# More held chunks at two stage ends, end statistics on GpSimd, and grouped output transfers in an encoder block

**Profile.** The page is one execution under the profiler, slowest core; times in us unless marked ns, Lnnn a source line. Parts: engine busy times, 40 slices in busy tenths (PEclk is TensorE's granted clock), DMA queues, the critical chain, the costliest instruction groups (busy, mean ns, idle before and its releaser), DMA issues.

```text
span 2605.9 us, 38186 instructions; the slowest of 8 cores (2601.9 to 2605.9 us)
## 1 busy us (share of the span) xinstructions
PE 2508.5 (96%) x14754; PEld 1408.2 (54%) x14754; DVE 1022.3 (39%) x1488; ACT 429.6 (16%) x771; POOL 304.4 (12%) x572
## 2 busy tenths in 40 slices
PE   1899999999999999999999999999999999999997
PEld 0566666666666666577544444444444444444445
DVE  5467545444455446647732224611021010210126
ACT  3422000000000013523511111500000000000013
POOL 1220211111111111000110100000000000000002
PEclk9999999999999999999999999999999999999998
DMA  9999998999998995743384553354444444444436
GB/s 232 161 165 207 188 172 144 155 158 160 163 153 141 167 156 115 150 93 66 75 187 81 90 100 57 65 97 81 74 80 73 81 73 74 81 75 73 67 61 166
DMA packets 104321, 310.07 MB, mean 119 GB/s; under 512 B 12240, under 2 KB 26960, under 8 KB 104016
## 3 DMA queue, kind: packets, MB, share of 16 engines
q0 software_dynamic: 79024, 260.12, 61.5%
q1 hardware_dynamic: 25120, 47.50, 5.7%
HBM read 546.09 MB, written 16.78 MB: 216 GB/s over the span
## 4 chain that ended last, share of the span: by engine, by line
PE 90%; DMA 4%; DVE 2%; ACT 2%; issue 1%; DVEq 0%; POOL 0%; SPq 0%; ACTq 0%; POOLq 0%
PE ps L275 90%; DMA ring<-w_head 2%; ACT nT L285 2%; DMA hT<-xT 1%; DVE U L289 1%; DMA ring<-w_out 1%; DVE rs L306 1%; DVE hT L300 0%; ACT L285 0%; DVE hT L289 0%; ACT rs L285 0%; POOL ring L322 0%; DVEq L1088 0%; SPq L337 0%; ACTq L1088 0%
## 5 line engine op out<-in xcount | busy, mean ns | idle before, releaser
L275 PE MATMUL ps<-nT,ring 128*128 128x352 bf16 (+3 forms) x9344 | 1652.6, 339 | 17.4 <-ACT nT L285 9.7
L275 PEld LDWEIGHTS ps<-nT,ring 128*128 128x128 bf16 x9344 | 912.8, 98 | 743.6 <-issue 30.5
L275 PE MATMUL ps<-U,ring 128*128 128x352 bf16 (+3 forms) x4480 | 800.7, 340 | 3.2 <-DMA ring<-w_out 3.2
L275 PEld LDWEIGHTS ps<-U,ring 128*128 128x128 bf16 x4480 | 437.1, 98 | 356.1 <-issue 4.8
L285 ACT ACTIVATE tmp<-ps 128x512 f32<-128x512 f32 (+1 forms) x268 | 142.6, 534 | 1709.4 <-PE ps L275 1674.4
L289 DVE TENSOR_TENSOR U<-tmp,ps 128x352 bf16<-128x352 f32 (+1 forms) x190 | 113.1, 597 | 771.9 <-PE ps L275 760.8
L300 DVE SCALAR_TENSOR_TENSOR hT<-ps,ghT,hT 128x352 f32<-128x352 f32 (+3 forms) x288 | 183.0, 636 | 367.3 <-PE ps L275 367.2
L385 DVE SCALAR_TENSOR_TENSOR ring<-ring,rs 128x2048 bf16<-128x2048 bf16 x112 | 253.0, 2285 | 12.2 <-DMA ring<-w_adaD 12.2
L322 POOL DMA_DIRECT2D ring<-w_in x212 | 112.5, 532 | 1195.4 <-PE ps L275 1178.4
L322 POOL DMA_DIRECT2D ring<-w_out x118 | 62.4, 530 | 563.4 <-PE ps L275 554.5
L285 ACT ACTIVATE nT<-hT 128x512 bf16<-128x512 f32 (+4 forms) x138 | 79.3, 583 | 201.6 <-DVE hT L300 190.5
(11 more groups left out here) (65 smaller groups left out, 570.1 us busy)
## 6 DMA issues: line engine op xcount, KB each, us to landing
ring<-w_in POOLq DMA_DIRECT2D x212, 512.0 KB, 6.6
ring<-w_adaD POOLq DMA_DIRECT2D x112, 512.0 KB, 10.9
ring<-w_out POOLq DMA_DIRECT2D x80, 512.0 KB, 6.2
hT<-xT SPq DMA_DIRECT2D x8, 2112.0 KB, 23.4
ring<-w_ada POOLq DMA_DIRECT2D x32, 512.0 KB, 18.1
ring<-w_out POOLq DMA_DIRECT2D x38, 384.0 KB, 5.9
hscr<-hT SPq DMA_DIRECT2D x16, 512.0 KB, 8.5
hT<-hscr SPq DMA_DIRECT2D x16, 512.0 KB, 13.2
```

What stands on the lines that cost most here:

```text
L275: e.matmul(o, l, r, start=st, stop=sp, skip_group_check=sk),
```

**Old kernel.**

| what | value |
| --- | --- |
| median of the runs | 2609.82 us |
| profiled execution, its own time | 2607.45 us |
| its span, slowest core | 2605.9 us |
| TensorE busy | 2508.5 us (96%) |
| VectorE / ScalarE / GpSimd busy | 39% / 16% / 12% |
| busy share of the DMA engines, 1030 to 1060 us | 0.93 |
| issue to landing, w_in into the ring (512 KB), median | 6.6 us |
| last block of hT, mean of one scale on GpSimd, 320 elements | 0.93 us |

**Task.**

```python
def rms_norm(x, g):
    xf = x.astype(jnp.float32)
    y = xf * lax.rsqrt(jnp.mean(xf * xf, axis=-1, keepdims=True) + EPS)
    return y.astype(x.dtype) * g

def swiglu(n, w_in, w_out):
    h, u = jnp.split(n @ w_in, 2, axis=-1)
    return (jax.nn.silu(h) * u) @ w_out

# in reference():
n = modulate(rms_norm(h, g_ffn1), ada[:, 0, 0], ada[:, 0, 1])
h = h + 0.5 * ada[:, 0, 2][:, None, :] * swiglu(n, w1_in, w1_out)
n = modulate(rms_norm(h, g_mix), ada[:, 1, 0], ada[:, 1, 1])
...
h = h + ada[:, 1, 2][:, None, :] * ((gate_a * y_a + gate_b * y_b) @ w_out)
n = modulate(rms_norm(h, g_ffn2), ada[:, 2, 0], ada[:, 2, 1])
h = h + 0.5 * ada[:, 2, 2][:, None, :] * swiglu(n, w2_in, w2_out)
return rms_norm(h, g_final)
```

**Modification.** FFN1's end and w_out hold ten chunks instead of eight. In the last stage the squares of RA and RB are summed over chunks by GpSimd in fp32, with one fp32 matmul for each block; RC keeps the ones matmuls. GpSimd scales RC's chunks 10 to 15 (before: every third). Outputs leave in groups: two chunks for RA and RB, three or four for RC.

```diff
--- before.py
+++ after.py
@@ -532,22 +532,22 @@
             held = {}
             for d in range(KC):
                 held[d] = fill(d)
-                ffn_out_mm(0, d, held[d], kn, TB3 if d < 8 else TB3[0:2], after)
-                if d < 8:
+                ffn_out_mm(0, d, held[d], kn, TB3 if d < 6 else TB3[0:2], after)
+                if d < 6:
                     spill(d)
-            for d in range(8, KC):
+            for d in range(6, KC):
                 ffn_out_mm(0, d, held[d], kn, TB3[2:3], after=None)
                 spill(d)
                 x, y = TB3[2]
                 op_act(nT[:, d, x:y], hT[:, d, x:y], AF.Square, [Bh.r(d, x, y)], [Bn.r(d, x, y)])
-                if d == 8:
+                if d == 6:
                     rms_stats(TB3[0:2])
                 else:
-                    rms_apply(1, d - 9, 0, 704)
-            for kc in range(7, KC):
+                    rms_apply(1, d - 7, 0, 704)
+            for kc in range(9, KC):
                 rms_apply(1, kc, 0, 704)
             acc = Bacc.ap3[:, 0, x:y]
-            for d in range(8, KC):
+            for d in range(6, KC):
                 op_tt(acc, acc, nT[:, d, x:y], ALU.add, [Bacc.r(0, x, y), Bn.r(d, x, y)], [Bacc.r(0, x, y)])
 
         def ffn1_late_norm(c):
@@ -856,14 +856,14 @@
             for d in range(KC):
                 held[d] = fill_kc(w_out[d])
                 out_mm(d, held[d], 0)
-                if d < 8:
+                if d < 6:
                     out_mm(d, held[d], 1)
             napp = 0
-            for i, d in enumerate(range(8, KC)):
+            for i, d in enumerate(range(6, KC)):
                 out_mm(d, held[d], 1)
                 if i == 0:
                     rms_stats(TB2[0:1])
-                else:
+                elif napp < KC:
                     for _ in range(2):
                         rms_apply(2, napp, *TB2[0])
                         napp += 1
@@ -995,14 +995,9 @@
         RB = (544, 864)
         RC = (864, T)
 
-        def final_out(kc, a, b):
-            S.add("sp", lambda e: e.dma_start(out=outv[:, kc, a - HALO:b - HALO], in_=hT[:, kc, a:b]),
-                  reads=[Bh.r(kc, a, b)], dma="o")
-
-        def final_scale(kc, a, b):
-            op_stt(hT[:, kc, a:b], hT[:, kc, a:b], pp[:, C_GF + kc:C_GF + kc + 1], rs[:, a:b], ALU.mult, ALU.mult,
-                   [Bh.r(kc, a, b), Bpp.r(0, C_GF + kc, C_GF + kc + 1), Brs.r(0, a, b)], [Bh.r(kc, a, b)])
-            final_out(kc, a, b)
+        def final_out(c0, c1, a, b):
+            S.add("sp", lambda e: e.dma_start(out=outv[:, c0:c1, a - HALO:b - HALO], in_=hT[:, c0:c1, a:b]),
+                  reads=[Bh.r(c, a, b) for c in range(c0, c1)], dma="o")
 
         def ffn2_last(fill, kn):
             nbanks[0] = 7
@@ -1015,6 +1010,23 @@
                 op_mm(psum[7][:, 0:y - x], ones_rms[:], nT[:, d, x:y], n == 0, n == KC - 1,
                       reads=[("ones_rms", 0, 1), Bn.r(d, x, y)], writes=[psr(7)])
 
+            def pool_acc(d, r):
+                x, y = r
+                acc = Bacc.ap3[:, 0, x:y]
+                seen[r] += 1
+                if seen[r] == 1:
+                    S.add("pool", lambda e, o=acc, i=nT[:, d, x:y]: e.tensor_copy(o, i),
+                          reads=[Bn.r(d, x, y)], writes=[Bacc.r(0, x, y)])
+                else:
+                    op_tt(acc, acc, nT[:, d, x:y], ALU.add, [Bacc.r(0, x, y), Bn.r(d, x, y)], [Bacc.r(0, x, y)], eng="pool")
+
+            def acc_root(r):
+                x, y = r
+                bk = new_bank()
+                op_mm(psum[bk][:, 0:y - x], ones32D[:], Bacc.ap3[:, 0, x:y], True, True,
+                      reads=[("ones32D", 0, 1), Bacc.r(0, x, y)], writes=[psr(bk)])
+                rms_root(bk, x, y)
+
             def after(d, x, y):
                 op_act(nT[:, d, x:y], hT[:, d, x:y], AF.Square, [Bh.r(d, x, y)], [Bn.r(d, x, y)])
                 if prescaled(d, (x, y)):
@@ -1023,53 +1035,60 @@
                            scale=pp[:, C_GF + d:C_GF + d + 1])
 
             def prescaled(d, r):
-                return (r == RB and d % 2 == 1) or (r == RC and d % 3 == 2)
-
-            def scale_out(kc, r):
+                return (r == RB and d % 2 == 1) or (r == RC and d >= 10)
+
+            def scale(kc, r):
                 a, b = r
                 if not prescaled(kc, r):
-                    final_scale(kc, a, b)
-                    return
-                op_tt(hT[:, kc, a:b], hT[:, kc, a:b], rs[:, a:b], ALU.mult,
-                      [Bh.r(kc, a, b), Brs.r(0, a, b)], [Bh.r(kc, a, b)], eng="pool")
-                final_out(kc, a, b)
+                    op_stt(hT[:, kc, a:b], hT[:, kc, a:b], pp[:, C_GF + kc:C_GF + kc + 1], rs[:, a:b], ALU.mult, ALU.mult,
+                           [Bh.r(kc, a, b), Bpp.r(0, C_GF + kc, C_GF + kc + 1), Brs.r(0, a, b)], [Bh.r(kc, a, b)])
+                else:
+                    op_tt(hT[:, kc, a:b], hT[:, kc, a:b], rs[:, a:b], ALU.mult,
+                          [Bh.r(kc, a, b), Brs.r(0, a, b)], [Bh.r(kc, a, b)], eng="pool")
 
             held = {}
+            for d in range(NSLOT):
+                held[d] = fill(d)
             for d in range(KC):
-                held[d] = fill(d)
                 ffn_out_mm(2, d, held[d], kn, [RA], after)
-                if d >= 2:
-                    stat_mm(d - 2, RA)
+                pool_acc(d, RA)
+                if d + NSLOT < KC:
+                    held[d + NSLOT] = fill(d + NSLOT)
             order = list(range(6, KC)) + list(range(6))
             for i, d in enumerate(order):
-                if i >= 10:
-                    held[d] = fill(d)
                 ffn_out_mm(2, d, held[d], kn, [RB, RC] if i < 6 else [RB], after)
-                if i == 0:
-                    stat_mm(14, RA)
-                    stat_mm(15, RA)
-                    rms_root(7, *RA)
-                else:
-                    scale_out(i - 1, RA)
-                    stat_mm(order[i - 1], RB)
-            scale_out(15, RA)
+                pool_acc(d, RB)
+                if i < 6:
+                    held[i] = fill(i)
+                if i == 1:
+                    acc_root(RA)
+                elif i > 1:
+                    scale(i - 2, RA)
+                    if i % 2 == 1:
+                        final_out(i - 3, i - 1, *RA)
             tail = order[6:]
             for i, d in enumerate(tail):
                 ffn_out_mm(2, d, held[d], kn, [RC], after)
                 if i == 0:
-                    stat_mm(order[-1], RB)
-                    rms_root(7, *RB)
+                    scale(14, RA)
+                    scale(15, RA)
+                    final_out(14, 16, *RA)
                     for e in order[:6]:
                         stat_mm(e, RC)
+                    acc_root(RB)
                 else:
+                    if i < 9:
+                        scale(2 * i - 2, RB)
+                        scale(2 * i - 1, RB)
+                        final_out(2 * i - 2, 2 * i, *RB)
                     stat_mm(tail[i - 1], RC)
-                    scale_out(i - 1, RB)
             stat_mm(tail[-1], RC)
-            for kc in range(9, KC):
-                scale_out(kc, RB)
             rms_root(7, *RC)
-            for kc in KALL:
-                scale_out(kc, RC)
+            for g in ((0, 4), (4, 7), (7, 10), (10, 13), (13, 16)):
+                for kc in range(*g):
+                    scale(kc, RC)
+            for g in ((0, 4), (10, 13), (4, 7), (13, 16), (7, 10)):
+                final_out(g[0], g[1], *RC)
 
         def ffn2_head():
             return split_head(w2_in, NH, ffn_evict, TB2[0:1], TB2[1:2], 3, mixer_late_norm)
```

**Predicted.** TensorE, busy for 96% of the span, was taken to bound the kernel. Gains of 3 + 2 + 3 + 4 + 3 = 15 us, less two for GpSimd beside VectorE, gave 2597 us, range 2589 to 2607.

**Effect.** Change in run time: -0.59%.

The changed kernel takes 2596.2 us against 2609.46 us, a ratio of 0.9941 (95% interval 0.9923 to 0.9958): 13.3 us less. In the profiled executions the slowest core's span falls from 2605.9 to 2594.6 us, only 11.3 us, because its first fp32 ones matmul starts 1.2 us earlier (1028.0 instead of 1029.2 us) although 3.6 us of matmuls were moved behind it; over the eight cores that start lies between 1018 and 1028 us after. In some executions a few cores ran at a lower granted clock and lost 10 us or more, so the times given with the experiments are medians of the executions in which no core did (2609.7 us for the kernel before), while the ratios are those of the comparison.

A forecast was written before the change was run, and what follows sets the result against it.

The forecast's parts named there:

- Held chunks at FFN1: At FFN1's end, two more held chunks give 3.6 us of cover, removing some 3 us of TensorE's 4.3 us wait for normalized chunks.
- The waits at the late block: At FFN1's end, the rest of the 4.3 us wait lies at the late block, which the change doesn't reach.
- Held chunks at w_out: At w_out, two more held chunks give 6.8 us of cover, removing about 2 us of TensorE's 2.4 us wait.
- Statistics on GpSimd: In the last stage, about 3 of 4.2 us of waits go; two fp32 matmuls replace 32 ones matmuls, 4 us less work.
- the new wait for GpSimd's last add: In the last stage, the second block's root now waits for GpSimd's last add, so only about 3 of 4.2 us go.
- Grouped outputs: At the kernel's end, five grouped transfers replace sixteen, so the last issues at about 2599 instead of 2603.0 us; 3 us taken.
- The 2 us taken off for GpSimd beside VectorE: Two us taken off the summed 15 us gain because GpSimd works beside VectorE.
- The way to the slower side: Ten held chunks fill all ten ring slots; if both next stages wait about 10 us for weights, the time is 2616 us.

**Why the prediction was right, and where a step of it was not.**

Main cause of the measured 13.3 us: TensorE stopped less and computed less in three places, while nothing was won behind its last matmul. By stretches between the same instructions of both kernels: FFN1's end 3.1 us, w_out 3.3 to 3.8 us by core, the last stage about 6.9 us (921.6 to 914.7 us from the start of FFN2 to the last matmul); the end lost 0.4 us on most cores (15.4 instead of 14.9 us behind the last matmul). The sum is 13 us. With the ten held chunks alone the kernel took 2603.2 us against 2609.7 us, with the statistics alone 2604.4 us, with the grouped outputs alone 2608.6 us. The forecast was 2597 us with a range of 2589 to 2607 us, and 2596.2 us was measured. That the total is so near is luck: single steps missed by up to 3.4 us, in both directions.

- Held chunks at FFN1, forecast 3 us out of 4.3 us of waits: 3.1 us measured, but not all of it waits. The counted waits of TensorE in that stretch fell only from 3.0 us (seven stops) to 1.2 us (two stops). The other 1.3 us went with the five stops saved, about 0.26 us each beyond the counted wait; what TensorE did in that time no run shows. The waits at the late block stayed at 1.3 us, as forecast.
- Held chunks at w_out, forecast 2 us out of 2.4 us of counted waits: too small. Before, the stop counted 1.97 us and cost 3.8 us on the six cores where the granted clock then fell to about half for some four microseconds, so that eight matmuls took 0.43 us each instead of 0.216. On the two cores whose clock stayed at 1.00 it cost 3.3 us, as TensorE stopped again for 0.46 us. With the ten held chunks alone, nothing else changed, the kernel took 6.5 us less, where the counted waits at both places give about 4 us.
- Statistics on GpSimd, forecast 4 us of work and 3 us of waits: the sum of 7 us was right, the split was not. The work came out near the forecast: a chunk of the first block takes 2.62 us instead of 2.80 us, one of the second 1.63 us instead of 1.77 us, together 5.1 us for sixteen of each, less 0.89 and 0.62 us for the two fp32 matmuls, so about 3.6 us. (The forecast put the 32 ones matmuls at 5.5 us; its own rate, 0.15 us for 320 columns, would make 6.2 us, but from start to start they took 0.21 and 0.13 us each, which is 5.5.) Counted waits fell only from 4.2 to 3.3 us; the new wait for GpSimd's last add, 0.9 us, was foreseen. Some 1.2 us are the clock: before, the stop of 1.6 us at the second block's root was followed by about four microseconds near half the clock on all eight cores. With held chunks alone, the two cores without that fall took 920.5 us for this stage and the six with it 921.6 to 921.7 us. With the statistics changed alone the fall is gone on seven of eight cores, and the stage is about 6 us shorter. The last 1.2 us or so of the 6.9 us are not traced to a row.
- Grouped outputs, forecast 3 us because the output issues ended at 2603.0 us, behind VectorE's last scales at 2599.1 us: this is the step that failed. The issues did end 4.3 us earlier against the span's end, but the span ends with the later of two things, the last output's landing and GpSimd's closing DRAIN, and the DRAIN ends 8.7 to 8.8 us behind GpSimd's last operation in every kernel here. Before, the DRAIN ended at 2605.7 us and the outputs had landed by 2604.5 us. Grouping the outputs alone moved the outputs 3.5 us ahead of the DRAIN and left the last matmul to the end at 15.0 us. The change even lengthens that part, since GpSimd scales six chunks at the end instead of five. With three of those chunks moved to VectorE the end came 2.0 us nearer to the last matmul, and with all six moved 5.2 us nearer: that kernel took 2591.4 us, 16.7 us less than the kernel before beside it. There the outputs land last. Whether single transfers would be slower there was not run.
- The 2 us taken off for GpSimd beside VectorE: not seen in TensorE's stretches; adding 320 columns of squares mostly took GpSimd 0.79 us within a chunk of 1.63 us.
- The way to the slower side, weights that come late because all ten slots are held (2616 us): it did not happen. After the change the view of waits has none on the ring at either place. (Twice 10 us on top of 2597 us would be 2617 us.)

So errors of opposite sign met: 3 us forecast for the outputs that never came and 0.4 us lost there, against 1.3 to 1.8 us too little at w_out and 2 us taken off needlessly.

**What to carry to other kernels.**

A stop of TensorE cost more here than the wait that the profile counted: 3.1 us for 1.8 us at FFN1's end, 3.3 to 3.8 us for about 2 us at w_out. Compare the stretch between two instructions that both kernels have, and look at the granted clock behind the stop. At the end of a program read the closing instruction of every engine, not only the last transfer: the latest one sets the end, and the name in a wait's row can be that of another engine. Work that moves to an otherwise idle engine near the end is not free if that engine's closing instruction ends long behind its last operation, as GpSimd's did here (8.8 us).

**What the runs showed of the hardware.**

GpSimd's closing DRAIN ended 8.7 to 8.8 us behind GpSimd's last operation on every core of all seven kernels, with six, five, three or no late chunks on GpSimd, whatever its own duration (10.7 to 16.0 us, counted from its issue). VectorE's ended 0.02 us behind its last scale (2586.85 and 2586.83 us in the changed kernel), TensorE's took 0.27 us, ScalarE's 0.34 us, SyncE's 7 ns. Why GpSimd's takes so long no run shows.

Scaling chunks on GpSimd beside VectorE did not let VectorE finish earlier: 10 scales on VectorE with 6 on GpSimd took VectorE 5.37 us, 13 with 3 took 5.36 us, and all 16 took 5.35 us. That is 0.54 us for one scale on VectorE in the first case and 0.33 us in the last. The Trainium skill (SBUF — State Buffer, SBUF: two separate sides) says that the two engines share a port pair that a VectorE operation with two SBUF inputs and a GpSimd operation that reads SBUF hold in turn, one fully blocking the other; these three runs agree with it, though no run has GpSimd's scales of this size alone.

The granted clock fell to about half behind some stops of TensorE of 1.6 to 2.0 us, and not behind others of the same length: behind a stop of 1.97 us at w_out, before, it fell on six cores and stayed at 1.00 on two. The Trainium skill (TensorE: Matmul & The Clock Gate, What's actually happening) names two levels, 1.2 and 2.4 GHz; the 0.50 and the doubled time of eight matmuls here agree with the lower.
